# Decoder step on one core: the last three slabs of the input projection multiplied tile by tile between the index-score groups

## Chip, cores and metric

The kernel runs on one core of a Trainium2 chip. It has five engines that work side by side: TensorE (PE in the profile; PEld is its weight load), VectorE (DVE), ScalarE (ACT), GpSimd (POOL) and SyncE (SP). The metric is the device time of one execution in microseconds (us).

## What is computed

Two layers of a hybrid decoder run over 288 tokens: 256 of a prompt, and 8 samples of 4 tokens each. After a first feed-forward half step, each layer projects the normed input and mixes it in three branches; the third is sparse attention with an index that chooses the keys.

```
h  = rms(x); u = h @ W_in                 # columns: rwkv (1792), conv, attention, gates
A: RWKV-7 time mixing on u's rwkv columns
B: short gated conv
C: q, k, v, qi, ki, wi = attn_project(u)
   s  = relu(einsum('bthd,bsd->bths', qi, ki) / 8)      # 8 index heads, every key
   sc = einsum('bths,bth->bts', s, wi / sqrt(8))
   idx = top_k(masked sc)                 # 64 keys for a prompt token, 256 for a sample's
   attention over the chosen keys only
x += W_out(gated sum of A, B, C); then a second feed-forward half step and a gated embedding
```

A sample token's keys are 2048 cached ones, in 16 pages of 128 which a page table names, and the 4 new ones.

## The kernel before

Everything is in float32, channels on partitions and 288 tokens along the free axis. `W_in`'s columns lie in memory as slabs of 256 columns (1 MB each), which SP loads into a ring of five. The last seven slabs hold the rwkv columns, 14 tiles of 128. Most slabs are multiplied by `dense3` (three passes over rounded and remaining parts). Three, numbers 51 to 53 of the layer, hold the tiles 8 to 13 and are multiplied by `dense` in plain float32: 8 matmuls of 128x128 by 128x288 for each tile, 16 for each slab. ScalarE copies each tile out of its bank with `rwkv_inputs` (lines 1167 and 1168 of the profile).

Each engine runs its own instructions in the order in which the code writes them, and waits on semaphores. Nothing is reordered. After the projection of the other slabs, a layer goes on like this:

- **Prompt index scores**: TensorE multiplies, ScalarE takes the relu, and VectorE sums over heads (line 1551).
- **Sample index scores**: ten groups. Group `i` of the first eight is 512 keys of four samples. `scores(i)` on TensorE waits for each sample's block of index keys, and multiplies it: 4 matmuls with 64 rows, 32 columns and 512 tokens, each into its own 32 columns of the array and of the bank. ScalarE takes the relu (line 1228), and TensorE then sums over heads by one matmul with `wsel`, written after the scores of the next group. Every second group VectorE copies the sums to `sidx` (line 1560). The last two groups are small.
- **Index blocks**: `kiring` holds four blocks. A block is four pages: GpSimd issues two of the DMAs and SP the other two (line 363). Block n may be issued only when the matmul of block n - 4 has marked `kiblock_free`.
- **Prompt top-k**: VectorE's `choose` (lines 1568 and 1570), 8 rounds for each of two halves of the prompt. It comes after all copies to `sidx`. TensorE's `project4(2)` runs at that time.
- **Prompt attention**: TensorE multiplies q by k (`prompt_mask` must be there), VectorE adds the mask and finds the maximum (lines 1584 to 1588), ScalarE takes the exponential, and so on for each half. Then comes `project4(1)`.
- **Sample attention**: TensorE multiplies the queries by 32 blocks of cached keys (`kv_blocks`, line 379, another ring of four), while VectorE chooses 256 keys for each sample token (lines 1610 and 1613) and makes a mask (its last operation is line 1640), for which TensorE then waits; 32 blocks of values follow.

SP's queue has, in this order: the slabs up to number 55, the index blocks, a wait for `rl_done` (the last sum over heads), four key blocks, slabs 56 to 58 (each waits until slab 51, 52 or 53 is used), and the other key and value blocks.

Of the kernel before, what the change touches and what calls it, by code (L numbers as in the profile page):

```python
# [37 lines left out]
DC = D // P  # L38
# [15 lines left out]
SLOTS, SLAB = 5, 2048  # L54
ROUNDED = 3
UC = 14
UX = 1 + NPR + NB * (NS + 1)
ZX = 2 + NPR + NB * (NS + 2)
NEG, TAKEN = -1e30, -3e38
# [4 lines left out]
_n = 0  # L64
for _name, _w in (("ffn1", 8), ("mix", 8), ("ffn2", 8), ("ple", 8), ("mu", UC), ("w0", 4), ("a0", 4), ("kk", 4),
                  ("ka", 4), ("rk", 4), ("lnw", 4), ("lnb", 4), ("cw", 12), ("qn", 1), ("kn", 1), ("in", 1)):
# [102 lines left out]
def build(nc, io, marks, found):  # L169
    ctx = ExitStack()  # L170
    with ctx:
# [11 lines left out]
        def sb(name, *shape, dt=F32):  # L183
            laid_out.append((name, shape, dt))
            return float32_names.enter_context(nc.sbuf_tensor(name, list(shape), dt))
# [9 lines left out]
        h = sb("h", P, DC, T)  # L195
# [8 lines left out]
        lora = sb("lora", P, 2, 512)  # L204
        sft = sb("sft", P, UC, NB)
        scv = sb("scv", P, 4, NB, 2)
        sho = sb("sho", P, UC, NB + 1)
        cvo = sb("cvo", P, 4, NB + 1, 2)
# [41 lines left out]
        c = Carve()  # L250
        uext = c(UC, UX)
        bgate, cgate, zx = c(4, T), c(4, T), c(4, ZX)
# [8 lines left out]
        scg = (sc, tmp[:, 0:KEYS])  # L261
        pt1_at = UC * UX + 2 * 4 * T + 4 * ZX + 4 * T + 2 * T + 2 * T + 4 * T + T + 4 * T + 3 * 256 + NB * 32 + 2 * NB * 32 + 2 * NSM
        ptg = (pt, arena[:, pt1_at:pt1_at + 17 * P].rearrange("p (a b) -> p a b", b=P))
# [3 lines left out]
        halves = oa[:, :, :].rearrange("p a t -> p (a t)")[:, 0:KEYS // 2]  # L267
        flags_at = UC * UX + 2 * 4 * T + 4 * ZX + 4 * T + 2 * T
        flags = arena[:, flags_at:flags_at + KEYS]
# [8 lines left out]

        r = Carve(UC * UX)
        gT, bon = r(4, T), r(4, T)  # L280
# [62 lines left out]
        def slab_in(g):  # L343

            return sems(f"slab_in{g % SLOTS}"), 16 * (g // SLOTS + 1)
# [114 lines left out]
        def _(eng):  # L460
            pe = Lane(eng, sems, marks, found)
# [3 lines left out]
            def use(kind):  # L465

                eng.wait_ge(*pe.next("bankA_free" if kind == "A" else "bankV_free"))
                b = (ringA if kind == "A" else ringV)[state[kind] % 4]
                state[kind] += 1
                return b  # L470

            def mm(out, lhsT, rhs, start=True, stop=True):
                state["last"] = nc.tensor.matmul(out, lhsT, rhs, start=start, stop=stop, skip_group_check=True)  # L473
# [4 lines left out]
            def last():  # L478

                ins, state["last"] = state["last"], None  # L480
                return ins

            def mark(name):

                if state["last"] is not None:
                    state["last"].then_inc(*pe.up("pe_step"))
                    state["last"] = None
                pe.mark(name)

            def slab():  # L490

                g = state["slab"]
                state["slab"] += 1
                eng.wait_ge(*slab_in(g))
                return ring[:, g % SLOTS, :]
# [9 lines left out]
            def dense(s, nk, cols, j, src, kind):  # L505

                ps = use(kind)
                sv = s[:, 0:nk * cols].rearrange("p (k n) -> p k n", n=cols)
                for kk_ in range(nk):
                    mm(ps[:, 0:T], sv[:, kk_, P * j:P * (j + 1)], src[:, kk_, :], start=kk_ == 0, stop=kk_ == nk - 1)  # L510
                return ps
# [43 lines left out]
            def mark_free(n, split=False):  # L555
                for _ in range(n):
                    mark("slab_used")
                    if split:
                        mark("split_used")

            def body(L):
# [10 lines left out]
                            ready = None  # L572
                        mark_free(1, True)

                def project4(n):
                    for _ in range(n):
                        s = slab()
                        for i in range(2):
                            dense(s, DC, 256, i, h, "A")
                            last().then_inc(*pe.up("bankA_full"))  # L580
                        mark_free(1)

                project(6, "h_ready")
# [27 lines left out]
                for i in range(3):  # L611
                    n = P if i < 2 else NSM
# [19 lines left out]
                def scores(i):  # L632
                    kb, grp = i // 2, i % 2
                    ps = use("A")
                    n = 512 if kb < 4 else NSM
                    for b4 in range(4):
                        b = 4 * grp + b4
                        if kb < 4:
                            slot = (NB * kb + b) % 4
                            eng.wait_ge(*pe.next(f"sp_kiblock_in{slot}", 32))  # L640
                            eng.wait_ge(*pe.next(f"pool_kiblock_in{slot}", 32))
                            rhs = kiring[0:HD, slot, :]
                        else:
                            rhs = kid[0:HD, NPR:T]
                        mm(ps[32 * b4:32 * b4 + 32, 0:n], qi0[0:HD, b, :], rhs)
                        if kb < 4 and b4 < 3:
                            mark("kiblock_free")
                    last().then_inc(*pe.up("bankA_full"))
                    if kb < 4:
                        mark("kiblock_free")  # L650

                out = None
                for i in range(11):
                    if i < 10:
                        scores(i)
                    if i >= 1:
                        kb, grp = (i - 1) // 2, (i - 1) % 2
                        n = 512 if kb < 4 else NSM
                        eng.wait_ge(*pe.after("rl_ready"))
                        if grp == 0:  # L660
                            out = use("V")
                        mm(out[0:NSM, 0:n], wsel[:, grp, :], rl[:, (i - 1) % 2, 0:n], grp == 0, grp == 1)
                        if grp == 0:
                            mark("rl_read")
                        else:
                            last().then_inc(*pe.up("bankV_full"))
                            mark("rl_read")
                mark("rl_done")

                eng.wait_ge(*pe.after("h_whole"))  # L670
                project4(2)

                for i in range(2):
                    eng.wait_ge(*pe.after("prompt_mask"))
# [15 lines left out]
                    for c4 in range(4):  # L690
# [4 lines left out]
                                mm(ps[HD * hh:HD * hh + HD, 0:P], vtok[:, kt, HD * c4:HD * c4 + HD],  # L695
                                   prT[:, 4 * c4 + 2 * hh + kt, :], kt == 0, kt == 1)
                        last().then_inc(*pe.up("bankV_full"))
                project4(1)

                nblk = 0  # L700

                def block_in():
# [6 lines left out]
                for grp in range(2):  # L709
                    for kb in range(5):  # L710
                        ps = use("A")
                        n = 512 if kb < 4 else NSM
# [15 lines left out]
                for grp in range(2):  # L728
                    for kb in range(5):
                        ps = use("V")  # L730
                        n = 512 if kb < 4 else NSM
# [4 lines left out]
                for grp in range(2):  # L736
                    eng.wait_ge(*pe.after("sample_exp"))
                    for j in range(0, 17, 4):
                        ps = use("A")
                        for i in range(j, min(j + 4, 17)):  # L740
                            n = P if i < 16 else NSM
# [48 lines left out]
                n = NSM  # L790
# [259 lines left out]
                for _ in range(4):  # L1050
                    s = slab3()
# [6 lines left out]
                for cp in range(4):  # L1058
                    for kind, src, nk in (("A", (h_r, h), DC), ("V", (ptk_r, ptk), 2)):
                        s = slab3()  # L1060
# [9 lines left out]
        def _(eng):  # L1070
# [7 lines left out]
            def take():  # L1078
                eng.wait_ge(*ac.next("bankA_full"))
                b = ringA[state["A"] % 4]  # L1080
                state["A"] += 1
                return b
# [45 lines left out]
            def body(L):  # L1128
# [35 lines left out]
                def rwkv_inputs(lo, hi):  # L1164
                    for i in range(lo, hi):
                        ps = take()
                        a(uext[:, i, 1:1 + NPR], ps[:, 0:NPR], ACT.Copy).then_inc(*ac.up("act_step"))
                        a(uext[:, i, 1 + NPR:UX].rearrange("p (b s) -> p b s", b=NB)[:, :, 1:1 + NS],
                               ps[:, NPR:T].rearrange("p (b t) -> p b t", t=NS), ACT.Copy).then_inc(*ac.up("bankA_free"))
# [19 lines left out]
                for i in range(3):  # L1189
                    n = P if i < 2 else NSM  # L1190
# [33 lines left out]
                for i in range(10):  # L1224
                    if i >= 2:
                        eng.wait_ge(*ac.after("rl_read"))
                    n = 512 if i < 8 else NSM
                    a(rl[:, i % 2, 0:n], take()[:, 0:n], ACT.Relu, scale=0.125).then_inc(*ac.up("bankA_free"))
                    ac.mark("rl_ready")
                eng.wait_ge(*ac.after("rl_read", 2))  # L1230
                rwkv_inputs(8, 12)

                for i in range(2):
                    for pos, hd in enumerate(sum(PAIRS, ())):
# [5 lines left out]
                    for c4 in range(4):  # L1240
                        a(prT[:, 4 * c4:4 * c4 + 4, :].rearrange("p a b -> p (a b)"), take(), ACT.Copy).then_inc(*ac.up("bankA_free"))
                        ac.mark("prompt_probsT")
                rwkv_inputs(12, UC)
                ac.mark("u_in")

                for grp in range(2):
                    if grp == 0:
                        eng.wait_ge(*ac.after("prompt_out"))
                    for kb in range(5):
                        n = 512 if kb < 4 else NSM  # L1250
# [7 lines left out]
                for grp in range(2):  # L1258
                    if grp:
                        eng.wait_ge(*ac.after("sidx_read"))  # L1260
                    for j in range(0, 17, 4):
                        n, m = (P, 512) if j < 16 else (NSM, P)
# [153 lines left out]
        def _(eng):  # L1416
# [73 lines left out]
            def body(L):  # L1490
# [216 lines left out]
                nc.vector.memset(uext[:, :, 0:1], 0.0).then_inc(*ve.up("dve_step"))  # L1707
                sv = uext[:, :, 1 + NPR:UX].rearrange("p a (b s) -> p a b s", b=NB)
                cp(sv[:, :, :, 0], sft[:, :, :]).then_inc(*ve.up("dve_step"))
# [399 lines left out]
```

## Time and profile before

| | |
|---|---|
| median of 3 runs | 2745.8 us (2741.73 to 2746.02) |
| profiled execution | 2740.7 us, its span from the first to the last instruction 2739.0 us |
| TensorE busy | 2291.6 us (84%), mean granted clock 0.876 |
| VectorE busy | 1477.4 us (54%) |
| ScalarE busy | 816.2 us (30%) |
| GpSimd busy | 242.0 us (9%) |

The granted clock is a share of TensorE's full 2.4 GHz, so 0.50 is 1.2 GHz. A matmul counts as busy at either clock, and a busy TensorE may therefore be one that streams slowly. In a timeline row the brackets give the idle time of the engine before the row, and what ended it. The profile records a float32 matmul as two instructions. Layer 0's sample index scores lie at about 404 to 467 us of the span, layer 1's at about 1763 to 1826 us.

### The profile page before, as it was taken

The page shows a single profiled execution, that of the slowest core. Times are in us where ns is not written, and L with a number is a line of the kernel's source. Part 1 is how long each engine was busy: PE and PEld are TensorE (multiplying, and loading weights), DVE is VectorE, ACT ScalarE, POOL GpSimd, SP SyncE. Part 2 cuts the span into 40 slices and gives each one's busy share as a digit, 9 for nine tenths or more (in the row PEclk, how much of TensorE's full clock was granted, in tenths as well). Part 3 has the DMA queues.
Part 4 walks back from the last instruction along what each step waited for, and adds up shares of the span by engine and source line. Part 5 has one row for each costly group of instructions (what it writes and reads, how often), then busy time and mean ns, then how long its engine had stood idle before and what let it go on. Part 6 is the DMA issues. An engine that isn't in the chain of part 4 may idle for free. (4 is left out here: it accounts for less than half of the span.)

```text
span 2739.0 us, 38182 instructions
## 1 busy us (share of the span) xinstructions
PE 2291.6 (84%) x15208; PEld 1916.8 (70%) x15208; DVE 1477.4 (54%) x1960; ACT 816.2 (30%) x1067; POOL 242.0 (9%) x414
## 2 busy tenths in 40 slices
PE   5998979759569598899889988897594895988997
PEld 5998962414258498899879988523142794988997
DVE  4554552893553655555555545438827526555555
ACT  3333430201121234333443334312001212433334
POOL 1000004243100000000010000133340000000000
PEclk9999985888688599999989999768786976999999
DMA  5443423355200044344444544234460000444443
GB/s 202 173 169 139 163 99 86 121 166 155 62 1 17 18 170 160 133 169 170 171 145 173 179 139 154 88 100 135 126 198 19 1 17 33 185 154 139 164 175 125
DMA packets 119538, 341.85 MB, mean 125 GB/s; under 512 B 18145, under 2 KB 75618, under 8 KB 88002
## 3 DMA queue, kind: packets, MB, share of 16 engines
q1 hardware_dynamic: 98482, 292.56, 30.9%
q0 software_dynamic: 17312, 41.78, 5.1%
q10 hardware_dynamic: 3568, 5.07, 0.5%
q8 instruction: 121, 1.98, 0.3%
q14 instruction: 55, 0.45, 0.0%
HBM read 334.28 MB, written 5.07 MB: 124 GB/s over the span
## 5 line engine op out<-in xcount | busy, mean ns | idle before, releaser
L473 PE MATMUL bank<-arena_r 128*128 128x288 f32 x4176 | 1105.1, 297 | 144.3 <-DVE h_r L1450 70.0
L473 PE MATMUL bank<-arena_r,ring_r 128*128 128x288 f32 (+1 forms) x3472 | 1033.0, 298 | 0.0
L473 PEld LDWEIGHTS bank<-arena_r 128*128 128x128 f32 x4176 | 755.7, 191 | 150.7 <-DVE h_r L1450 73.4
L473 PE MATMUL bank<-h_r,arena_r 128*128 128x288 f32 (+1 forms) x2448 | 731.1, 299 | 0.0
L1445 DVE TENSOR_TENSOR ring_r<-ring,arena_r 128x2048 fp32r<-128x2048 f32 x234 | 529.5, 2288 | 312.4 <-ACT arena_r L1094 290.2
L473 PE MATMUL bank<-arena 128*128 128x128 f32 (+13 forms) x3256 | 596.7, 380 | 80.4 <-DMA arena<-in_k 25.3
L473 PEld LDWEIGHTS bank<-arena_r,ring_r 128*128 128x128 f32 (+1 forms) x3472 | 662.0, 191 | 0.0
L473 PEld LDWEIGHTS bank<-arena 128*32 128x32 f32 (+8 forms) x3256 | 306.2, 167 | 364.5 <-issue 155.5
L1094 ACT ACTIVATE arena_r<-ring 128x2048 fp32r<-128x2048 f32 x234 | 444.3, 1910 | 378.2 <-PE bank L473 377.2
L473 PEld LDWEIGHTS bank<-h_r,arena_r 128*128 128x128 f32 (+1 forms) x2448 | 468.5, 191 | 0.7
L1475 DVE TENSOR_TENSOR arena<-bank,arena 128x288 f32<-128x288 f32 x88 | 40.2, 457 | 272.2 <-PE bank L473 272.2
L363 POOL DMA_DIRECT2D arena<-in_ki x128 | 66.9, 522 | 815.0 <-PE bank L473 767.7
L473 PE MATMUL bank<-arena,cst 128*128 128x288 f32 (+3 forms) x100 | 51.3, 673 | 91.8 <-DVE arena L1640 50.7
L476 PE MATMUL bank<-cst,arena 128*128 128x128 f32 (+1 forms) x230 | 46.8, 357 | 71.2 <-DVEq L335 38.8
L473 PEld LDWEIGHTS bank<-arena,cst 128*128 128x128 f32 (+2 forms) x100 | 25.2, 269 | 115.5 <-DVE arena L1640 50.9
L379 POOL DMA_DIRECT2D arena<-in_k x128 | 90.8, 709 | 159.5 <-PE bank L473 104.8
L1115 ACT ACTIVATE arena<-bank 128x288 f32<-128x288 f32 x88 | 36.2, 411 | 188.6 <-PE bank L473 188.6
L476 PEld LDWEIGHTS bank<-cst,arena 128*128 128x128 f32 (+1 forms) x230 | 35.8, 180 | 79.1 <-DVEq L335 40.1
L379 POOL DMA_DIRECT2D arena<-in_v x128 | 68.9, 538 | 160.0 <-PE bank L473 121.8
L1610 DVE MAX8 arena<-oa 64x8 f32<-64x1040 f32 x64 | 79.1, 1237 | 2.2
L473 PE MATMUL bank<-tmp,cst 128*128 128x288 f32 (+1 forms) x156 | 49.9, 475 | 35.3 <-ACT tmp L1099 20.7
L1613 DVE MATCH_REPLACE8 oa<-arena,oa 64x1040 f32<-64x1040 f32 x62 | 75.5, 1217 | 0.0
(269 smaller groups left out, 1644.9 us busy)
## 6 DMA issues: line engine op xcount, KB each, us to landing
ring<-in_w SPq DMA_DIRECT2D x240, 1024.0 KB, 4.9
arena<-in_k SPq DMA_DIRECT2D x128, 128.0 KB, 3.6
arena<-in_k POOLq DMA_DIRECT2D x128, 128.0 KB, 3.5
arena<-in_v SPq DMA_DIRECT2D x128, 128.0 KB, 3.2
arena<-in_v POOLq DMA_DIRECT2D x128, 128.0 KB, 3.3
arena<-in_ki POOLq DMA_DIRECT2D x128, 32.0 KB, 2.0
arena<-in_ki SPq DMA_DIRECT2D x128, 32.0 KB, 2.0
arena<-in_s POOLq DMA_DIRECT2D x2, 1024.0 KB, 5.2
```

What stands on the lines that cost most here:

```text
L363: eng.dma_start(kiring[0:HD, n % 4, PAGE * p:PAGE * (p + 1)], one(io["ki"][bass.ds(at, 1)])).then_inc(*ln.up(f"{who}_kiblock_in{n % 4}", 16))
L379: eng.dma_start(dst, src).then_inc(*ln.up(f"{who}_kvblock_in{n % 4}", 16))
L473: state["last"] = nc.tensor.matmul(out, lhsT, rhs, start=start, stop=stop, skip_group_check=True)
L476: state["last"] = nc.tensor.transpose(out, in_, C("ident")[0:in_.shape[0], 0:in_.shape[0]])
L1094: a(as_r(slab_r[:, m_ % ROUNDED, :]), ring[:, SPLIT[m_] % SLOTS, :], ACT.Copy).then_inc(*ac.up("act_step"))
L1115: a(hid[:, j, :], ps[:, 0:T], ACT.Silu).then_inc(*ac.up("bankA_free"))
L1445: tt(as_r(w_), w_, as_r(slab_r[:, m_ % ROUNDED, :]).bitcast(F32), ALU.subtract).then_inc(*ve.up("dve_step"))
L1475: tt(hid[:, j, :], take()[:, 0:T], hid[:, j, :], ALU.mult).then_inc(*ve.up("bankV_free"))
L1610: nc.vector.max(out=best[0:2 * NSM, i:i + 8], in_=halves[0:2 * NSM, :]).then_inc(*ve.up("dve_step"))
L1613: nc.vector.match_replace(out=halves[0:2 * NSM, :], in_to_replace=best[0:2 * NSM, i:i + 8], in_values=halves[0:2 * NSM, :], imm_value=TAKE ...
```

## The change

The tiles of slabs 51 to 53 are multiplied one at a time after the scores of groups 1 to 6, each ahead of the sum over heads that follows there. `project4` and its two places are gone; ScalarE copies each tile right after the relu of the same group. A slab is marked as used after its second tile. The wait for `h_whole` (the unrounded input of `dense`) moves to the start of the loop. No instruction of arithmetic is added or removed, and SP's and GpSimd's queues keep their order.

```diff
+TILE_AT = (1, 2, 3, 4, 5, 6)
...
-                def project4(n):
-                    for _ in range(n):
-                        s = slab()
-                        for i in range(2):
-                            dense(s, DC, 256, i, h, "A")
-                            last().then_inc(*pe.up("bankA_full"))
+                held = []
+
+                def project_tile(i):
+                    if i == 0:
+                        held.append(slab())
+                    dense(held[-1], DC, 256, i, h, "A")
+                    last().then_inc(*pe.up("bankA_full"))
+                    if i == 1:
                         mark_free(1)
...
                 out = None
+                eng.wait_ge(*pe.after("h_whole"))
                 for i in range(11):
                     if i < 10:
                         scores(i)
+                    if i in TILE_AT:
+                        project_tile(TILE_AT.index(i) % 2)
                     if i >= 1:
...
                 mark("rl_done")
 
-                eng.wait_ge(*pe.after("h_whole"))
-                project4(2)
...
-                project4(1)
-
                 nblk = 0
...
                     ac.mark("rl_ready")
+                    if i in TILE_AT:
+                        rwkv_inputs(8 + TILE_AT.index(i), 9 + TILE_AT.index(i))
                 eng.wait_ge(*ac.after("rl_read", 2))
-                rwkv_inputs(8, 12)
...
-                rwkv_inputs(12, UC)
                 ac.mark("u_in")
```

TensorE's queue in layer 0, from the sample index scores to the first key blocks, before. Rows `32x512` are score matmuls and sums over heads, `h,ring` is the projection, `128x256` is the prompt's q by k, and `128x128` its transposes:

```order
L473 MATMUL bank<-arena 32x512 x39
L473 MATMUL bank<-arena 32x32 x4
L473 MATMUL bank<-arena 32x512
L473 MATMUL bank<-arena 32x32 x6
L473 MATMUL bank<-h,ring 128x288 x32
L473 MATMUL bank<-arena 128x256 x8
L476 MATMUL bank<-cst,arena 128x128 x16
...
L473 MATMUL bank<-arena 64x128 x16
L473 MATMUL bank<-h,ring 128x288 x16
L473 MATMUL bank<-arena 32x512 x32
```

The start of the same stretch now (two tiles of six, and what follows the last). Between the tiles stand one sum over heads and four score matmuls, and no projection is left behind the scores:

```order
L474 MATMUL bank<-arena 32x512 x8
L474 MATMUL bank<-h,ring 128x288 x8
L474 MATMUL bank<-arena 32x512 x5
L474 MATMUL bank<-h,ring 128x288 x8
L474 MATMUL bank<-arena 32x512 x5
...
L474 MATMUL bank<-h,ring 128x288 x8
L474 MATMUL bank<-arena 32x512 x6
L474 MATMUL bank<-arena 32x32 x4
L474 MATMUL bank<-arena 32x512
L474 MATMUL bank<-arena 32x32 x6
L474 MATMUL bank<-arena 128x256 x8
```

ScalarE's queue there before: ten relus (line 1228), then the copies of four tiles.

```order
L1228 ACTIVATE arena<-bank 128x512 x8
L1228 ACTIVATE arena<-bank 128x32 x2
L1167 ACTIVATE arena<-bank 128x256
L1168 ACTIVATE arena<-bank 128x8x4
L1167 ACTIVATE arena<-bank 128x256
L1168 ACTIVATE arena<-bank 128x8x4
```

And now, where line 1230 is the relu. Each tile's copy stands ahead of the next relu, so a relu also waits for the tile ahead of it.

```order
L1230 ACTIVATE arena<-bank 128x512 x2
L1169 ACTIVATE arena<-bank 128x256
L1170 ACTIVATE arena<-bank 128x8x4
L1230 ACTIVATE arena<-bank 128x512
L1169 ACTIVATE arena<-bank 128x256
L1170 ACTIVATE arena<-bank 128x8x4
```

## Rows read from the trace of the kernel before

**Rows 1.** The page: TensorE's granted clock in 40 slices of the span, in tenths.

```profile
PEclk9999985888688599999989999768786976999999
```

**Rows 2.** Windows of layer 0: engines' busy us (instructions), granted clock, DMA share, GB/s.

```profile
429.00:437.00 8.00, 8.00 (x11) 0.90 (x10) 0.00 (x0) 0.60 (x1) 4.44 (x9) 0.50 0.25 67
475.00:484.00 9.00, 9.00 (x39) 7.06 (x38) 8.34 (x28) 0.94 (x4) 0.00 (x0) 1.00 0.59 189
590.00:628.00 38.00, 13.80 (x18) 5.90 (x19) 30.91 (x29) 2.12 (x2) 0.00 (x0) 0.50 0.04 14
```

**Rows 3.** Timeline of TensorE, layer 0: start, us, what, [idle before].

```profile
413.49 53.33 PE L473 MATMUL bank<-arena 64*32 64x512 f32 x88 [1.74 <-DMA arena<-in_ki]
...
466.75 17.73 PE L473 MATMUL bank<-h,ring 128*128 128x288 f32 x64
```

**Rows 4.** Timeline of the weight loads, two for each matmul, layer 0.

```profile
417.90 0.19 PEld L473 LDWEIGHTS bank<-arena 64*32 64x32 f32 x4 [1.66 <-issue]
419.71 0.18 PEld L473 LDWEIGHTS bank<-arena 64*32 64x32 f32 x2 [1.63 <-DMA arena<-in_ki]
421.67 0.17 PEld L473 LDWEIGHTS bank<-arena 64*32 64x32 f32 x2 [1.78 <-DMA arena<-in_ki]
423.51 0.18 PEld L473 LDWEIGHTS bank<-arena 128*32 128x32 f32 x2 [1.67 <-issue]
```

**Rows 5.** Timeline of GpSimd issuing index blocks, layer 0.

```profile
405.06 0.52 POOL L363 DMA_DIRECT2D arena<-in_ki  x1 [387.88 <-PE bank L473]
...
419.04 0.52 POOL L363 DMA_DIRECT2D arena<-in_ki  x1 [0.38 <-issue]
420.77 0.52 POOL L363 DMA_DIRECT2D arena<-in_ki  x1 [1.21 <-PE bank L473]
...
457.62 0.52 POOL L363 DMA_DIRECT2D arena<-in_ki  x1 [0.38 <-issue]
```

**Rows 6.** Timeline of ScalarE: first and last of seven relus, layers 0 and 1.

```profile
416.16 0.60 ACT L1228 ACTIVATE arena<-bank 128x512 f32<-128x512 f32 x1 [8.34 <-PE bank L473]
...
462.01 0.60 ACT L1228 ACTIVATE arena<-bank 128x512 f32<-128x512 f32 x1 [7.08 <-PE bank L473]
...
1774.10 0.60 ACT L1228 ACTIVATE arena<-bank 128x512 f32<-128x512 f32 x1 [7.93 <-PE bank L473]
...
1821.31 0.60 ACT L1228 ACTIVATE arena<-bank 128x512 f32<-128x512 f32 x1 [7.06 <-PE bank L473]
```

**Rows 7.** Timeline of VectorE: start of the top-k, and the waits behind it, both layers.

```profile
467.07 0.43 DVE L1568 MAX8 m<-arena 128x8 f32<-128x256 f32 x1
...
485.64 0.69 DVE L1584 TENSOR_TENSOR arena<-bank,arena 128x512 f32<-128x512 f32 x1 [1.24 <-PE bank L473]
...
1844.54 0.69 DVE L1584 TENSOR_TENSOR arena<-bank,arena 128x512 f32<-128x512 f32 x1 [0.76 <-PE bank L473]
```

**Rows 8.** Timeline of ScalarE: copies of the first two projection tiles, layer 0.

```profile
472.93 0.39 ACT L1167 ACTIVATE arena<-bank 128x256 f32<-128x256 f32 x1 [6.48 <-PE bank L473]
...
476.75 0.39 ACT L1167 ACTIVATE arena<-bank 128x256 f32<-128x256 f32 x1 [3.35 <-PE bank L473]
```

**Rows 9.** Windows of one us each, layer 0, as rows 2.

```profile
404.00:405.00 1.00, 0.12 (x4) 0.00 (x0) 0.93 (x3) 0.60 (x1) 0.00 (x0) 1.00 0.00 0
405.00:406.00 1.00, 0.00 (x0) 0.00 (x0) 0.93 (x3) 0.60 (x1) 0.56 (x2) 0.92 0.05 14
...
470.00:471.00 1.00, 1.00 (x4) 0.68 (x4) 0.92 (x3) 0.00 (x0) 0.81 (x2) 0.65 0.60 124
```

**Rows 10.** Timeline of TensorE: third slab, key blocks, sample mask, layers 0 and 1.

```profile
513.54 8.03 PE L473 MATMUL bank<-h,ring 128*128 128x288 f32 x32
521.50 1.94 PE L473 MATMUL bank<-arena 128*32 128x512 f32 x16
...
614.20 14.71 PE L473 MATMUL bank<-arena,cst 32*128 32x512 f32 x20 [26.55 <-DVE arena L1640]
...
1972.87 12.74 PE L473 MATMUL bank<-arena,cst 32*128 32x512 f32 x16 [24.15 <-DVE arena L1640]
```

## The prediction

> **What bounds the kernel now.** I read the 40 slices first. TensorE's clock is at 9 tenths or more in most of them, and falls to 5 to 8 tenths where the attention and rwkv work stands [rows 1]. The change lies in that part, so I read its stretches one by one. During the sample index scores TensorE is busy for 8.00 of 8.00 us, at a clock of 0.50, and VectorE has nothing to do [rows 2]. The next stretch is the other way round: VectorE is busy (8.34 of 9.00 us) with the top-k, and TensorE runs the four projection tiles beside it at full clock. Late in the sample's own top-k VectorE is busy 30.91 of 38.00 us and TensorE 13.80 [rows 2].
>
> The reader should see who waits for whom. VectorE starts the prompt's top-k at 467.07, when the last group of scores is summed. From there to its first use of q by k it works without a break, and then it waits 1.24 us in layer 0 and 0.76 in layer 1 [rows 7]. TensorE's mask matmuls wait 26.55 and 24.15 us for VectorE's mask [rows 10]. So the path runs through the index scores (TensorE and block loads) up to 467.07, and through VectorE from there to the mask.
>
> What paces the scores? A group takes (462.01 - 416.16) / 6 = 7.64 us in layer 0, and (1821.31 - 1774.10) / 6 = 7.87 in layer 1 [rows 6]. GpSimd issues a DMA every 0.52 + 0.38 = 0.90 us, so eight of them for four blocks take 7.2: it has a slack of only some 0.4 us in a group. That slack is a wait for TensorE: 1.21 us before the issue at 420.77 [rows 5]. TensorE waits for the loads in its turn, at 419.71 and 421.67 [rows 4]. Neither engine alone bounds the stage. It is a loop through the ring of four blocks.
>
> I write this loop down for two groups, since a block freed in one is the same slot as the block needed four later:
> - sum over heads 1.84 (423.51 - 421.67 is one such matmul's length at half clock), and first score matmul 1.84 [rows 4]
> - GpSimd restarts: the matmul at 417.90 ends at 419.74, and the issue follows at 420.77, so 1.03 [rows 4, 5]
> - seven more issue steps of 0.90: 6.30 [rows 5]
> - last load lands: issued 419.04, matmul at 421.67, so 2.63 [rows 4, 5]
> - the last score matmul, 1.84.
>
> That is 1.84 + 1.84 + 1.03 + 6.30 + 2.63 + 1.84 = 15.48, or 7.74 a group. The rows give 7.64 and 7.87, so I trust the loop.
>
> **The change, part by part.** In each layer 6 tiles of 8 matmuls move into this stage.
>
> *Four tiles leave the cover of the prompt's top-k.* They took 17.73 us there [rows 3], beside 17.33 us of VectorE's own work (467.07 to 485.64, less the 1.24) [rows 7]. The gain is only what VectorE waited behind them: 1.24 and 0.76, since q by k now stands ready in the banks. That is -2.0 for both layers. It can't be more, because the rest of that time was VectorE's own.
>
> *Two tiles leave the place behind the prompt attention.* They took 8.03 us there, and the key blocks wait behind them (521.50) [rows 10]. The key blocks now start about 8 us earlier. But the result meets the mask, where TensorE waited 26.55 and 24.15 us anyway. The wait grows by about 8, and the gain is 0. The three slabs 56 to 58 also load earlier, at `rl_done`; nothing in the rows waits for them.
>
> *Six tiles enter the score stage.* Copies of two warm tiles start 476.75 - 472.93 = 3.82 apart [rows 8]; The four tiles less a cold-started one of 6.07 give (17.73 - 6.07) / 3 = 3.89; I use 3.88 for a warm one. A tile that starts at half clock took 472.93 - 466.75 = 6.18 less the copy's reaction, 6.07: the clock rose at about 470.7, 3.9 us after the tile began [rows 3, 8, 9]. While a tile runs, no block is freed, so its whole length enters the loop. At full clock a score matmul and a sum take 1.94 / 2 = 0.97 (two matmuls in sequence for each of four blocks side by side took 1.94) [rows 10]. Hence:
> - *warm all through*: 3.88 + 0.97 + 0.97 + 1.03 + 6.30 + 2.63 + 0.97 = 16.75, 8.38 a group. Against 7.74: +0.64, times 6 = +3.8 a layer.
> - *each tile starts cold and warms*: 6.07 + 0.97 + 0.97 + 1.03 + 6.30 + 2.63 + 1.84 = 19.81, 9.90 a group. +2.16, times 6 = +13.0 a layer.
> - *all cold*: a tile of 2 x 3.88 = 7.76, then 7.76 + 3 x 1.84 + 9.96 = 23.24, 11.62 a group: +23.3 a layer.
>
> Which clock is granted is the step without a row, as tiles between scores don't occur before. The bounds come from two rows: the clock rose 3.9 us into dense tiles, and it fell at about 405.9, under 2 us after TensorE had stopped at 404.1 [rows 9]. Between two warm tiles there would be some 4.5 us (8.38 - 3.88) with one sum over heads, a few narrow scores of 64 rows by 32 columns, and waits. In 53.33 us of such work the clock stayed at 0.50 [rows 2, 3]. So it should rise in each tile and fall between some of them. I take half of each, (3.8 + 13.0) / 2 = +8.4 a layer.
>
> *The tail.* From the last full relu to the top-k is 467.07 - 462.01 = 5.06 us at half clock [rows 6, 7]. If the clock is still up after the sixth tile, it may be about 2.4 less; I take half, -1.2 a layer.
>
> *ScalarE.* A relu now waits for the tile ahead of it in the queue. But its group's scores come behind that tile on TensorE anyway: 0. The wait for `h_whole` at the loop's start: VectorE makes h long before 404, so 0. If it were late, TensorE's scores would stand behind it, and the loads behind those.
>
> **Sum.** Layer 0: 8.4 - 1.2 - 1.2 = 6.0. Layer 1: 8.4 - 1.2 - 0.8 = 6.4. Both: +12.4. The profiled execution of 2740.7 us becomes 2753.1. It lies 5.1 below the median of the runs shown, 2745.8; on that the same sum gives 2758.2. I say 2758.
>
> **The rivals.** *Warm, and nothing to see (0.23).* The clock rises in the first tile and stays up. Then a layer changes by 3.8 - 2.4 - 1.0 = +0.4, in both +0.8: 2746.6. For it: TensorE has hardly a break there. Against it: the same engine without a break ran at 0.50 in these very scores [rows 2]. The Trainium skill, "TensorE: Matmul & The Clock Gate", part 1, has busy work release the clock, and a stretch of idleness bring it back. By that rule alone this rival would hold, and the time be 2746.6; but the 0.50 at 8.00 us busy of 8.00 disagrees with it for narrow work. The same page's section on oscillation tells of a kernel whose short bursts start cold again after each wait for a load, which is the forecast here.
>
> *All cold (0.07).* +23.3 - 1.0 = +22.3 a layer, 2790. Against it: a cold tile would last 7.76 us of dense work, and the clock rose after 3.9 of it.
>
> *Faster by issue (0.06).* If the ring had the slack, the pace would be GpSimd's 7.2 against 7.64 (-2.6 in six groups), with -2.4 in the tail and -1.0 behind the top-k: -6.0 a layer, 2734. It decides where tile, sum, first and last matmul together are under 2 x 7.2 - 9.96 = 4.4 us; a warm tile alone is 3.88, and the four make 6.8.
>
> *Faster by the third slab (0.04).* Its 8.03 us count in full in both layers, in a warm stage: 2745.8 - 16.1 - 2.0 + 2 x (3.8 - 2.4) = 2730.5. Against it: the 26.55 and 24.15 us of waiting behind it [rows 10].
>
> **How the numbers follow.** The forecast, slower by a mixed clock, has 0.60; its own range is from one cold start a layer (3.8 + 1.5 - 2.4 - 1.0 = +1.9, each cold start being 9.2 / 6 = 1.5) to six (13.0 - 1.0 = +12.0): 2750 to 2770. The range for 8 in 10 takes in the warm case and a little beyond the six cold starts: 2743 to 2772. About what this kernel's measurement can tell is 0.2%, 5.5 us. Slower is 0.60 + 0.07 = 0.67, the warm rival is the 0.23 within it, and the two faster ones make 0.10.
>
> **What would show it.** Right: relus of groups 2 to 8 some 8.4 to 9.9 us apart, GpSimd waiting for TensorE for more than 1.21 us in a group, a clock in the stage that goes between 0.50 and 1.00, the top-k's start some 6 to 8 us later after the stage's begin, no wait at the first line-1584 row, and a wait of 30 us or more before the mask matmuls. Wrong: relus at 7.3 to 7.7 us with a clock at 1.00, which is the warm or the issue rival; or less than 20 us of waiting at the mask, which would make the third slab's place count.

## The result: slower by 0.7%, and where the time went

| | median us | range | runs |
|---|---|---|---|
| before | 2744.84 | 2741.73 to 2746.02 | 4 |
| after | 2765.11 | 2764.56 to 2766.76 | 4 |

The ratio is 1.0072, with a 95% interval of 1.0059 to 1.0085: 20.3 us slower. The profiled execution took 2764.56 us with a span of 2762.8, so 23.8 us more span than before. The numbers below are from that execution. Line numbers have moved by 1 on TensorE and GpSimd (L474, L364) and by 2 on ScalarE and VectorE (L1230 is the relu, L1586 the first use of q by k, L1642 the end of the sample mask).

The timeline of TensorE in layer 0's sample index scores, after (start, us, what, idle time before; a tile is x16, a score or a sum over heads x2):

```profile
412.14 3.61 PE L474 MATMUL bank<-arena 64*32 64x512 f32 x4 [0.37 <-DMA arena<-in_ki]
415.69 6.00 PE L474 MATMUL bank<-h,ring 128*128 128x288 f32 x16
421.62 2.04 PE L474 MATMUL bank<-arena 128*32 128x512 f32 x10
423.59 4.15 PE L474 MATMUL bank<-h,ring 128*128 128x288 f32 x16
427.66 2.69 PE L474 MATMUL bank<-arena 128*32 128x512 f32 x6
431.21 1.01 PE L474 MATMUL bank<-arena 64*32 64x512 f32 x2 [0.85 <-DMA arena<-in_ki]
433.03 1.81 PE L474 MATMUL bank<-arena 64*32 64x512 f32 x2 [0.81 <-DMA arena<-in_ki]
434.77 6.69 PE L474 MATMUL bank<-h,ring 128*128 128x288 f32 x16
441.39 2.04 PE L474 MATMUL bank<-arena 128*32 128x512 f32 x10
443.36 4.15 PE L474 MATMUL bank<-h,ring 128*128 128x288 f32 x16
...
454.21 5.52 PE L474 MATMUL bank<-h,ring 128*128 128x288 f32 x16
459.66 2.04 PE L474 MATMUL bank<-arena 128*32 128x512 f32 x10
461.63 4.15 PE L474 MATMUL bank<-h,ring 128*128 128x288 f32 x16
...
471.03 6.78 PE L474 MATMUL bank<-arena 64*32 64x512 f32 x26 [0.68 <-DMA arena<-in_ki]
486.77 3.94 PE L474 MATMUL bank<-arena 64*128 64x256 f32 x16 [8.95 <-DVE arena L1579]
```

Where [rows 3] had 53.33 us of scores in one piece, the tiles now come in a pattern of two. Tiles 1, 3 and 5 take 6.00, 6.69 and 5.52 us; tiles 2 and 4, and the sixth at 461.63, take 4.15 each. After a long tile all four blocks are there, and the sum and four scores run in one go (x10 in 2.04). After a short one TensorE waits for blocks (0.85, 0.81). Windows of one us show the clock there (length, TensorE's busy us and instructions, granted clock, DMA share, GB/s):

```profile
432.00:433.00 1.00, 0.22 (x1) 1.00 0.22 70
433.00:434.00 1.00, 0.97 (x2) 0.56 0.33 75
...
439.00:440.00 1.00, 1.00 (x3) 0.52 0.24 68
440.00:441.00 1.00, 1.00 (x5) 1.00 0.11 31
```

The clock falls to 0.50 at about 433, behind the two waits for the last blocks ahead of tile 3, and is back at 1.00 from 440, late in that tile. So every second tile starts at 1.2 GHz. The same happens before tile 5, and before the last scores (6.65 of the 7 us from 471 to 478 are busy, at 0.50). Tile 1 starts cold for another reason: the scores ahead of it run at 0.50 already (3.63 of the 4 us from 411 to 415 are busy, at 0.50).

GpSimd, which issues the block loads, now waits for TensorE where [rows 5] showed 1.21 us:

```profile
424.60 0.52 POOL L364 DMA_DIRECT2D arena<-in_ki  x1 [5.10 <-PE bank L474]
425.50 0.52 POOL L364 DMA_DIRECT2D arena<-in_ki  x1 [0.38 <-issue]
...
430.92 0.52 POOL L364 DMA_DIRECT2D arena<-in_ki  x1 [0.38 <-issue]
...
444.37 0.52 POOL L364 DMA_DIRECT2D arena<-in_ki  x1 [5.70 <-PE bank L474]
```

From one restart to the next, 444.37 - 424.60 = 19.77 us, each step has a row: seven issue steps to 430.92, 6.32; landing at 433.03, 2.11; the last score at half clock, 1.74; tile 3, started cold, 6.62; sum and scores, 1.97; restart, 1.01. The sum is 19.77. The next loop, from 444.37 to a restart at 462.64, takes 18.27, with tile 5 at 5.52 us. The other tile of the pair, the short one at 423.59, isn't in it: by then the blocks are free, and GpSimd issues the next loads while that tile runs.

The relus, first and last of the six groups in both layers (answers to [rows 6]):

```profile
415.80 0.60 ACT L1230 ACTIVATE arena<-bank 128x512 f32<-128x512 f32 x1 [7.95 <-PE bank L474]
...
473.01 0.60 ACT L1230 ACTIVATE arena<-bank 128x512 f32<-128x512 f32 x1 [6.72 <-PE bank L474]
...
1784.30 0.60 ACT L1230 ACTIVATE arena<-bank 128x512 f32<-128x512 f32 x1 [7.77 <-PE bank L474]
...
1844.41 0.60 ACT L1230 ACTIVATE arena<-bank 128x512 f32<-128x512 f32 x1 [6.59 <-PE bank L474]
```

A group takes (473.01 - 415.80) / 6 = 9.54 us and (1844.41 - 1784.30) / 6 = 10.02, against 7.64 and 7.87 before. VectorE then, first top-k row of each layer and first use of q by k (answers to [rows 7]):

```profile
478.06 0.43 DVE L1570 MAX8 m<-arena 128x8 f32<-128x256 f32 x1
...
495.43 0.69 DVE L1586 TENSOR_TENSOR arena<-bank,arena 128x512 f32<-128x512 f32 x1
...
1849.47 0.43 DVE L1570 MAX8 m<-arena 128x8 f32<-128x256 f32 x1
```

And TensorE at the sample mask in both layers (answers to [rows 10]):

```profile
624.30 14.71 PE L474 MATMUL bank<-arena,cst 32*128 32x512 f32 x20 [33.83 <-DVE arena L1642]
...
1996.28 14.45 PE L474 MATMUL bank<-arena,cst 32*128 32x512 f32 x18 [34.17 <-DVE arena L1642]
```

The sum in layer 0: six groups +11.36, a start 0.36 earlier, so the top-k starts 10.99 later. The wait ahead of L1586 is gone, and the mask comes 624.30 - 614.20 = 10.10 later. Layer 1 begins its scores 10.20 later (1784.30 against 1774.10), gets 12.90 in its six groups, and its mask comes 23.41 later than before. That is nearly all of the 23.8 us.

### The profile page after: what moved, and what is told of

It reads as the page before. It is cut to its first block and busy times, and to the rows that moved or that the text cites. A ratio compares the mean times of both kernels' runs of the same rounds, so it can differ in the third digit from the quotient of the medians.

```text
span 2762.8 us, 38182 instructions
## 1 busy us (share of the span) xinstructions
PE 2263.6 (82%) x15208; PEld 1921.3 (70%) x15208; DVE 1477.8 (53%) x1960; ACT 815.7 (30%) x1067; POOL 242.0 (9%) x414
## 5 line engine op out<-in xcount | busy, mean ns | idle before, releaser
L474 PE MATMUL bank<-arena_r 128*128 128x288 f32 x4176 | 1104.8, 297 | 145.2 <-DVE h_r L1452 70.8
L474 PE MATMUL bank<-arena_r,ring_r 128*128 128x288 f32 (+1 forms) x3472 | 1032.5, 297 | 0.0
L474 PEld LDWEIGHTS bank<-arena_r 128*128 128x128 f32 x4176 | 755.2, 190 | 151.5 <-DVE h_r L1452 74.2
L474 PE MATMUL bank<-h_r,arena_r 128*128 128x288 f32 (+1 forms) x2448 | 730.8, 299 | 0.0
L474 PEld LDWEIGHTS bank<-arena_r,ring_r 128*128 128x128 f32 (+1 forms) x3472 | 661.8, 191 | 0.0
L474 PE MATMUL bank<-arena 128*128 128x128 f32 (+13 forms) x3256 | 559.4, 369 | 102.5 <-DMA arena<-in_k 22.7
L474 PEld LDWEIGHTS bank<-arena 128*32 128x32 f32 (+8 forms) x3256 | 306.3, 168 | 337.2 <-issue 114.8
L474 PEld LDWEIGHTS bank<-h_r,arena_r 128*128 128x128 f32 (+1 forms) x2448 | 468.3, 191 | 0.7
L474 PE MATMUL bank<-arena,cst 128*128 128x288 f32 (+3 forms) x100 | 51.5, 676 | 109.1 <-DVE arena L1642 68.0
L364 POOL DMA_DIRECT2D arena<-in_ki x128 | 66.9, 522 | 839.4 <-PE bank L474 792.1
L474 PEld LDWEIGHTS bank<-arena,cst 128*128 128x128 f32 (+2 forms) x100 | 25.3, 270 | 132.8 <-DVE arena L1642 68.2
L474 PE MATMUL bank<-tmp,cst 128*128 128x288 f32 (+1 forms) x156 | 49.8, 475 | 35.5 <-ACT tmp L1101 20.9
```

The costliest lines, as they stand in the source:

```text
L364: eng.dma_start(kiring[0:HD, n % 4, PAGE * p:PAGE * (p + 1)], one(io["ki"][bass.ds(at, 1)])).then_inc(*ln.up(f"{who}_kiblock_in{n % 4}", 16))
```

## The experiments

Each ratio is to the kernel before in runs of the same job, whose medians were 2748.0 (half_tiles, e1_odd, e2_even, ring6_after), 2748.7 (ring6_before, keep_warm, e3_pairs, late1) and 2747.5 us (warm_odd, ring5_after, ring6_late2). The expected times below are set beside some 2745 us, so a time of these jobs lies some 3 us high, and the ratio is the better measure. Groups and tiles are counted as in the change, by the loop's `i`.

The theory: the stage is a loop through the four block slots, in which one tile of each two counts in full, and the counted one starts cold (*ring*). The rival: TensorE has more work in the stage, and each tile costs its length whatever its place (*engine*).

### Three tiles instead of six, in the odd places, and in the even ones

```diff
-TILE_AT = (1, 2, 3, 4, 5, 6)
+TILE_AT = (1, 3, 5, 99, 99, 99)     # e1_odd; 99: under the prompt's top-k
+TILE_AT = (2, 4, 6, 99, 99, 99)     # e2_even
```

> Three tiles stay between the scores, behind groups 1, 3 and 5; the other three follow the scores under the prompt's top-k. Ring theory: the loop through the four block slots spans two groups, and only the tile that lies between one group's last score and the next group's first freed block counts in it; the other tile of the two groups is covered by the loads. Then three tiles cost as much as six: two groups take about 19 us in the stage as in the changed kernel, and the time is about 2765 us. Engine theory: each tile costs its own share of TensorE's time, so half the tiles cost half: a stretch of 5 to 6 us a layer instead of 11, and about 2754 us.

Measured: 2771.48 us, ratio 1.0087 (1.0070 to 1.0104). Half of the tiles cost as much as all six: the interval overlaps that of the change (1.0059 to 1.0085).

> As the run with three tiles at groups 1, 3 and 5, but at groups 2, 4 and 6. Ring theory: the same pattern one group later, two groups in 18 to 20 us, about 2760 to 2765 us. Engine theory: about 2754 us, the same as for the odd groups.

Measured: 2758.07 us, ratio 1.0032 (1.0019 to 1.0044). TensorE with the odd places, layer 0:

```profile
435.60 6.58 PE L474 MATMUL bank<-h,ring 128*128 128x288 f32 x16
442.11 3.01 PE L474 MATMUL bank<-arena 128*32 128x512 f32 x12
448.09 3.74 PE L474 MATMUL bank<-arena 64*32 64x512 f32 x4 [2.96 <-DMA arena<-in_ki]
...
455.56 6.84 PE L474 MATMUL bank<-h,ring 128*128 128x288 f32 x16
```

With the short tile gone, its place is taken by a wait for blocks (2.96), and the loop is as long as before. The engine theory wanted about half of the loss here, and fails.

The even places lie lower than I expected, and taken alone their ratio is the engine theory's (2754 beside 2745 is 1.003). What that theory can't give is the difference between the two kernels, 1.0032 and 1.0087 for the same three tiles in the same stage. The tiles of the even places and the scores behind the last, layer 0:

```profile
426.15 6.92 PE L474 MATMUL bank<-h,ring 128*128 128x288 f32 x16
...
446.48 5.30 PE L474 MATMUL bank<-h,ring 128*128 128x288 f32 x16
...
464.92 6.31 PE L474 MATMUL bank<-h,ring 128*128 128x288 f32 x16
471.16 4.56 PE L474 MATMUL bank<-arena 128*32 128x512 f32 x32
```

From the relu beside the first of these tiles (426.31) to the one beside the last (465.09) are two whole loops of 19.39 us on average, as long as the others. But the first group, 7.70 us, holds no tile, and behind the last tile all blocks are there: the loop isn't closed a third time, and the last scores run at full clock. So the relus are 9.13 us apart over six groups (9.89 in the odd places). The six executions of this kernel spread from 2753.46 to 2763.25 us, with a mean granted clock of 0.880 in the shortest and 0.874 in the longest, which is the one profiled.

### Two tiles in each odd place

```diff
-TILE_AT = (1, 2, 3, 4, 5, 6)
+TILE_AT = (1, 1, 3, 3, 5, 5)
```

> The six tiles stand in pairs behind groups 1, 3 and 5. Ring theory: both tiles of a pair lie in the loop and none is covered, so two groups take 19.8 + 4.1 = 23.9 us, +12 us a layer against the changed kernel, about 2788 us. Engine theory: the same work in the same stage, 2765 us, and less if the second tile of a pair finds the clock up.

Measured: 2795.31 us, ratio 1.0171 (1.0149 to 1.0194). It is the same work on the same engine in the same stage, but 1.0% of the time (about 27 us) dearer than the change itself: a pair takes 9.88 to 10.30 us in one piece and counts whole. Relus are 11.74 us apart, 23.5 for two groups where I had 23.9. The 2788 us that I gave are a ratio of 1.016, inside the interval.

### Half of each tile

This kernel leaves out half of the sum over the input channels for the six tiles.

```diff
-                    dense(held[-1], DC, 256, i, h, "A")
+                    dense(held[-1], DC // 2, 256, i, h, "A")
```

> Each of the six tiles multiplies 4 of its 8 chunks of rows (half of the sum for the last three slabs is left out). Ring theory with a clock that never rises in so short a tile: loop of two groups 19.8 - 6.7 + 3.9 = 17.0, or 18 to 19 if scores and sums run at half clock too, so 2753 to 2762 us and a clock of 0.50 in the stage. If the cost were a fixed one for each switch between the two kinds of work, it would stay at 2765 us.

Measured: 2758.29 us, ratio 1.0033 (1.0020 to 1.0047). With the others it gives layer 0's cost of two groups against the length of the counted piece: none 15.28 us (7.64 twice), half a tile started cold (3.7 to 3.8) 17.06, a cold tile (5.5 to 6.7) 19.07, a pair (9.9 to 10.3) 23.5. I had expected a clock of 0.50 throughout, and it did rise: the second, fourth and sixth half tiles took 2.21 us each.

### Six block slots

```diff
-        kiring = arena[:, kv_at:kv_at + 2048].rearrange("p (a b) -> p a b", b=512)
+        kiring = arena[:, kv_at:kv_at + 3072].rearrange("p (a b) -> p a b", b=512)
...
-                if n >= 4:
+                if n >= 6:
```

The indices `n % 4` become `n % 6`, and SP loads six blocks ahead. It was put into the changed kernel and into the kernel before.

> The changed kernel with six index block slots instead of four (the sums' buffer moves behind them), and six blocks loaded ahead instead of four. Tiles and order on TensorE are unchanged. Ring theory: two more slots give the loads 3.6 us of slack, the loop no longer binds, and a group takes GpSimd's 7.2 to 7.8 us instead of 9.5: some 11 us less a layer, about 2743 us. Engine theory: TensorE's work is the same, so the time stays at about 2765 us.

Measured: 2733.94 us, ratio 0.9955 (0.9939 to 0.9972). The pace came as expected (7.54 us), but the time is some 9 us lower. In layer 0 the top-k starts at 460.23, 17.8 us earlier than with four slots: 12.0 are the six groups, 3.9 a first relu that comes earlier (411.90 against 415.80), and 1.9 the last scores at full clock. I had counted the first of the three.

> The kernel before with six index block slots instead of four and six blocks loaded ahead; no tile between the scores. It tells how much of the gain of the changed kernel with six slots is that of the slots. If the slots give it nearly all: the first group comes 4 us earlier and the pace goes from 7.6 to 7.2 to 7.5 us, so -5 to -6 us a layer and about 2737 us, within 4 us of the changed kernel with six slots. If the moved tiles bring the gain once the loop is loose: 2744 us or more. The scores stay at a clock of 0.50.

Measured: 2739.21 us, ratio 0.9961 (0.9949 to 0.9973). TensorE of the changed kernel with six slots, layer 0:

```profile
434.11 4.15 PE L474 MATMUL bank<-h,ring 128*128 128x288 f32 x16
438.19 2.03 PE L474 MATMUL bank<-arena 128*32 128x512 f32 x8
440.79 1.04 PE L474 MATMUL bank<-arena 64*32 64x512 f32 x2 [0.57 <-DMA arena<-in_ki]
441.76 4.15 PE L474 MATMUL bank<-h,ring 128*128 128x288 f32 x16
```

And its windows (busy us of PE, PEld, DVE, ACT, POOL, each with instructions; clock, DMA share, GB/s):

```profile
433.00:453.00 20.00, 18.71 (x69) 9.73 (x70) 0.68 (x1) 2.74 (x7) 11.30 (x23) 1.00 0.27 71
```

All tiles but the first are warm, and the waits for blocks are 0.4 to 0.6 us. With the slots there, the tiles cost nothing that can be measured: the two ratios can't be told apart. So the change loses its 20 us by way of the slots, and the gain of 0.4% is the slots', not the change's. In the kernel before they bring it less by the pace (7.52 us a group against 7.64) than by a first relu 4.6 us earlier (411.57 against 416.16). ring6_after has the lowest median of all kernels here, but it can't be told from ring6_before.

### Five block slots

```diff
-                if n >= 4:
+                if n >= 5:
```

> The changed kernel with five index block slots in place of four, five loaded ahead. Ring theory: the first block of each group can be fetched during the tile, so the loop loses two issue steps, 1.8 us in two groups of 19.1 to 19.8: 17.3 to 18 for two groups if the clock still falls ahead of every second tile (about 8.8 a group, 2754 to 2757), and down to GpSimd's pace of 7.5 a group (2735 to 2740) if the shorter wait keeps the clock up. If the slots are not the bound: as the changed kernel, 2763 to 2767.

Measured: 2741.75 us, ratio 0.9983 (0.9973 to 0.9994); 7.96 us a group in layer 0 and 8.22 in layer 1, with the clock at 1.00 from 421 to 463. One slot more takes back 24 us of the changed kernel's time, more than the 2 x 5.4 us that two issue steps are worth (1.80 in each of three pairs, two layers). Most of the rest fits the clock, which the shorter waits no longer let fall; some 1 us a layer is an earlier first relu. The ratio is at the upper end of the faster case that I gave (2740 beside 2745 is 0.998), the time 2 us above it.

### The clock alone: extra matmuls while TensorE waits

An extra matmul writes into the place that the next score overwrites. First it stood ahead of the third and fourth score of groups 2 to 7:

```diff
+                        if b4 >= 2 and 2 <= i < 8:
+                            mm(ps[32 * b4:32 * b4 + 32, 0:512], C("blk")[:, 0:32], cst[:, 0:512])
```

> The changed kernel (four slots), and in groups 2 to 7 one more matmul of 128 rows, 32 columns and 512 tokens ahead of the third and of the fourth sample's score, where TensorE waits for a block; its result is overwritten. Clock part of the ring theory: if this keeps the clock at 1.00, the tile that counts in the loop takes 4.1 us instead of 6.6, and last score and sum half of theirs, so two groups take 16.5 to 17.5 us instead of 19.8, and the time is 2746 to 2753 us though TensorE has more work. Occupancy alone (the clock doesn't matter): two more matmuls in a group, so 2765 us or more.

Measured: 2773.29 us, ratio 1.0100 (1.0078 to 1.0121). I expected a gain and got a loss. TensorE, layer 0:

```profile
443.52 1.04 PE L474 MATMUL bank<-cst 128*32 128x512 f32 x2
444.49 1.04 PE L474 MATMUL bank<-arena 64*32 64x512 f32 x2
445.46 1.05 PE L474 MATMUL bank<-cst 128*32 128x512 f32 x2
446.44 1.04 PE L474 MATMUL bank<-arena 64*32 64x512 f32 x2
447.41 4.15 PE L474 MATMUL bank<-h,ring 128*128 128x288 f32 x16
```

The clock did stay at 1.00 (40.00 us busy of 40.00 from 425 to 465), but the four matmuls run one after another, 0.97 us each, and fill TensorE: 9.93 us a group. It had become the bound itself. So I took the extra ones out of the groups that had no wait, and left them in groups 3, 5 and 7 (the fourth, sixth and eighth):

```diff
+                        if b4 >= 2 and i in (3, 5, 7):
+                            mm(ps[32 * b4:32 * b4 + 32, 0:512], C("blk")[:, 0:32], cst[:, 0:512])
```

> The changed kernel with one extra 128x32x512 matmul ahead of the third and of the fourth score in groups 4, 6 and 8 only (the loop's i = 3, 5, 7), where TensorE waited for the blocks and the clock fell. In the other groups nothing is added, so TensorE doesn't become the bound as it did when every group had them. Ring theory with the clock as the mis-sized term: the clock stays at 1.00 into tiles 3 and 5, so two groups take issue steps 6.32 + landing 2.11 + last score 0.97 + warm tile 4.10 + sum and scores 2.0 + restart 1.01 = 16.5 us instead of 19.1 to 19.8, that is about 8.3 to 8.6 a group from group 3 on; layer 0 gives back 6 to 8 us with the tail, both layers 12 to 16: 2749 to 2753. If the clock is not what costs: 19 us for two groups as before, and 2763 to 2767.

Measured: 2757.76 us, ratio 1.0029 (1.0019 to 1.0039). TensorE and GpSimd, layer 0:

```profile
434.60 1.05 PE L474 MATMUL bank<-cst 128*32 128x512 f32 x2
435.58 1.04 PE L474 MATMUL bank<-arena 64*32 64x512 f32 x2
436.55 4.15 PE L474 MATMUL bank<-h,ring 128*128 128x288 f32 x16
440.63 2.03 PE L474 MATMUL bank<-arena 128*32 128x512 f32 x8
```

```profile
426.94 0.52 POOL L364 DMA_DIRECT2D arena<-in_ki  x1 [4.92 <-PE bank L474]
...
443.61 0.52 POOL L364 DMA_DIRECT2D arena<-in_ki  x1 [2.58 <-PE bank L474]
```

Tile 3 now takes 4.15 us, and the loop 443.61 - 426.94 = 16.67 us where I had expected 16.5; the changed kernel had 19.77. Work was added, and the time fell by about 0.4% of the kernel before (ratios 1.0072 and 1.0029, intervals apart). An added matmul shortens nothing by itself, and tile 3 is what became shorter, so at least about 10 of the 20 us are the clock. The time itself is 5 us above the range I gave, though the ratio is at its upper end (2753 beside 2745 is 1.003): the first two groups, whose tile 1 still starts cold (5.49), take 18.07 us from relu to relu, and the next two 17.36, with score and extra matmul queued behind each other.

### The third slab behind the key blocks

In the kernel before, one slab (late1), or two together with six block slots (ring6_late2), are multiplied after the 32 key blocks, and SP loads the slabs that wait for them later.

```diff
-                project4(1)
-
                 nblk = 0
...
+                project4(1)     # after the last key block; ring6_late2: project4(2)
```

> The kernel before with the third slab's two tiles (8 us) moved from ahead of the key blocks to behind them, where TensorE waits for VectorE's mask; SP loads that slab's successor behind the first four value blocks. No tile between the scores. If the place ahead of the key blocks costs nothing, as the prediction had it, the time is that of the kernel before, 2744 to 2749 us, and the mask's wait is still over 15 us. If the 8 us counted, it is 2730 us.

Measured: 2747.1 us, ratio 0.9992 (0.9979 to 1.0005).

> The kernel before with six index block slots, and with the second and third of the last three slabs multiplied behind the key blocks instead of under the prompt's top-k and ahead of the key blocks (their loads moved the same way). Two tiles stay under the prompt's top-k, none stands between the scores. If the wait at the first q by k comes from the tiles under the top-k it is gone or smaller, and the time is that of six slots alone less 0 to 2 us: 2736 to 2740 beside 2747. If the third slab's place mattered it would be 2730 or less, or over 2745 where the mask then waits.

Measured: 2737.44 us, ratio 0.9965 (0.9951 to 0.9979). TensorE of ring6_late2, layer 0:

```profile
575.98 15.79 PE L475 MATMUL bank<-h,ring 128*128 128x288 f32 x64
609.53 14.71 PE L475 MATMUL bank<-arena,cst 32*128 32x512 f32 x20 [17.77 <-DVE arena L1641]
```

15.79 us of tiles right ahead of the mask leave 17.77 us of waiting. The place of the third slab is free, so taking it out of there could gain nothing. Whether the tiles under the top-k are worth 0 or 2 us can't be told: ring6_before (0.9961) and ring6_late2 (0.9965) are the same within their intervals.

## Why the prediction held, and the term that was too small

- **The loop.** It held: its steps, each read from a row, make 19.77 us, and tiles, pairs, halves and slots all move the time as the loop says. The restart was 1.01 us (1.03 in the sum), the seven issues 6.32 (6.30). That the sum for a cold tile (19.81) comes so near is partly luck: the landing was 0.52 us shorter (2.11, not 2.63) and the tile 0.55 longer (6.62, not 6.07).
- **The six tiles.** This term was mis-sized: 8.4 us a layer, measured 11.4 in layer 0 and 12.9 in layer 1. I had bounds of 3.8 (all warm) and 13.0 (each starting cold) and took the middle, since about half of the tiles would start cold. Three of six did. But the loop of two groups counts only one of its two tiles, and it is always the cold one: for tiles 3 and 5 the cold start comes from the same waits for blocks that close the loop, and tile 1 follows scores at 0.50. By the prediction's own two sums a cold start of the counted tile costs 19.81 - 16.75 = 3.06 us and one of the other tile nothing, while its range took 1.5 for each of six. The odd places alone showed it (2771 us). An average over tiles was the wrong average; the bound of 13.0, which counts one cold tile in each loop, was nearly the answer. Some 1.5 us of layer 1 come from one late issue: GpSimd was idle for 2.09 us ahead of it instead of 0.38, and the score at 1821.53 waited 2.52 us. The cause isn't in the rows.
- **Which clock.** The clock does go between 0.50 and 1.00, as the forecast had it. The Trainium skill, "TensorE: Matmul & The Clock Gate", section "HAM oscillation", tells of bursts that start cold after each wait for a load. The trace agrees for the pair of tiles, not for each tile: the clock fell behind waits of 0.85 and 0.81 us ahead of tile 3, and tile 4 was warm. The Trainium skill's rule in part 1 of that page, that busy work releases the clock, fits the 128-row, 128-column tiles: the clock rose to 1.00 within tiles 1, 3 and 5. It doesn't fit the scores of the kernel before with six slots, busy for 44.69 of 45.00 us at 0.50 (busy us of PE, PEld, DVE, ACT, POOL; clock, DMA share, GB/s):

```profile
413.00:458.00 45.00, 44.69 (x61) 4.79 (x60) 2.04 (x3) 3.59 (x6) 22.44 (x43) 0.50 0.24 64
```

- **The tail.** -1.2 a layer didn't come: from the last full relu to the top-k it is 478.06 - 473.01 = 5.05 us, as before, at a clock of 0.50. The clock fell in the waits after tile 6. The tail would have been shorter with the clock up: 473.95 - 470.82 = 3.13 us in warm_odd.
- **The first wait at q by k.** Gone, as predicted. In layer 0, from the top-k's start to the sample's top-k, VectorE takes 45.90 us and not 46.79, a gain of 0.9. In layer 1 it is 46.47 against 46.15: the 0.76 is lost again, mostly in longer waits for TensorE's products with the values (line 1602, four rows: 3.81 us against 3.09).
- **The third slab, and ScalarE.** 0 was right for both: the wait at the mask grew to 33.83 and 34.17 us, and late1 shows no change. The relus waited for TensorE (6.72 and 6.59 us at the last ones), not for a copy.
- **The signs.** The wait at the mask, the missing wait at q by k, the changing clock and GpSimd's waits (5.10, 5.70 us) came as forecast. The relus didn't stand 8.4 to 9.9 us apart but alternated, from 7.5 to 11.1 in layer 0, and layer 1's mean of 10.02 is above that range. The top-k of layer 0 started 11.35 us later after the stage's begin, not 6 to 8, by the tiles' term and the tail.

In the sum: +12.4 us predicted, 23.8 in the profiled span. Of the 11.4 between them the tiles are 7.5 (3.0 and 4.5), the missing tail 2.4 and q by k about 1.4. The medians, 20.3 apart, show 3.5 less, as the execution profiled before lay 4.1 us under its median (2740.7 against 2744.84) and the one after only 0.6 (2764.56 against 2765.11). So the time came out inside the range and above my number. The warm rival (2746.6) failed on the clock in the waits, the issue rival (2734) on the slack that the four slots don't have. With six slots the condition of each holds: groups at GpSimd's pace, at full clock.

## What to carry to other kernels

Work put "into the gaps" of a stage that runs as a loop through a few buffers needn't be free, even if every engine has gaps: write the loop down and see whether the new work stands between the last use of a buffer and the next free. If it does, an added buffer may be worth more than any placing of the work (here one slot took back 24 us). And where only some instances of the added work count, ask which ones: they may be the expensive ones, as here, where both followed from the same wait.

## What the runs showed of the hardware

- A sum over heads and four scores (64 rows, 32 columns, each in its own column group) took 1.97 us, two steps of 0.97, when all blocks were there: the four scores cost what one does. Where an extra matmul of 128 rows stood ahead of each of the last two scores, all four ran one after another (0.97 each), also where the column groups differ. Which property of theirs keeps them apart wasn't tried.
- Busy time alone didn't tell the clock. Narrow scores 99% busy for 45 us had 0.50; once tiles of 128 by 128 stood between them, waits of 0.4 to 0.6 us in each group left it at 1.00, and with five slots single waits of 0.86 and 1.60 us did too. In the changed kernel it fell where two waits (0.85 and 0.81) stood around one narrow score.
- Adding matmuls made the kernel faster than the changed one (warm_odd), or slower (keep_warm), by which groups they stood in.
